# First weights of each weight stage loaded, split and waited for in pieces, in a two-block fp32 model kernel on one core

## The chip, the core and the metric

The kernel runs on one NeuronCore of one Trainium2 chip. The metric is the device time of one launch in microseconds; the time of a kernel is the median of its runs. One core means no exchange between cores and one set of 16 DMA engines for everything.

## What is computed

Two blocks on 1024 tokens of width 1024, all in fp32. The first has a pooling layer and a layer with windowed attention, each followed by a SwiGLU feed-forward; the second mixes a gMLP branch with an RWKV-7 branch. Cut to what the weight stages compute:

```python
def swiglu(h, w_gate_up, w_down):              # D_FF = 2816, twice (f0, f1)
    gate, up = jnp.split(h @ w_gate_up, 2, axis=-1)
    return (jax.nn.silu(gate) * up) @ w_down
# layer 1 of the first block
kv_in = rms_norm(hs, kv_norm)
k = kv_in @ w_k + b_k                          # 128 columns
v = kv_in @ w_v + b_v
q = h @ w_q + b_q                              # 1024 columns; h = rms_norm(hs, ...)
hs = hs + rms_norm(o @ w_o + b_o, ...)         # o: attention over a window of 128
# second block
mod = jax.nn.silu(c) @ w_ada + b_ada           # shift, scale, gate
p = (x * (1 + scale) + shift) @ w_in           # 3*512 columns, then 17*128 columns
out = concatenate([gmlp(p_a), rwkv7(p_b)]) @ w_out
x = layer_norm(ALPHA * x + gate * out, ...)
```

## The kernel before

The program is a chain of stages that run strictly one after another: each stage is a block of its own (`nc.Block()`), at whose end all engines meet, so nothing of a stage is loaded before the one ahead has ended. Activations lie in SBUF across the stages as two fp32r tiles, `b.XH` and `b.XL` (a value rounded and the rest). A weight is treated the same way inside its stage: it lands in `raw`, ScalarE copies it rounded into `wH` (`ACT.Copy`), VectorE subtracts and leaves the rest in `wL`, and TensorE makes three matmuls for each of the 8 chunks of the contraction (`KC = 8`, chunk k): high by high, high by low, low by high.

Seven stages are weight stages, of three kinds.

**Feed-forward, `ffn_stage`, L568: `f0` (1040 tokens in slices of 348, 346, 346) and `f1` (1024 tokens in two slices of 512).** The columns are walked in 22 chunks of 128 (q). For each, `raw[:, 0]` holds the gate columns and `raw[:, 1]` the up columns, 512 KB each. SP issues both (L612, L615). ScalarE splits gate (L643), then up (L645); VectorE follows (L695, L697) and raises `glo` and `ulo`. TensorE waits for `ulo` of the chunk (L759), so for all of gate and up, and then, per slice, makes 24 matmuls for gate and 24 for up (L769 to L771). SP loads the next gate once `glo` says that `raw[:, 0]` is free. GpSimd clears the accumulator `Y` meanwhile (L634).

**Feature-wise projection, `project_features`, L831: `w_q_` (w_k, w_v, then w_q in 8 chunks, 10 in all) and `w_in_b_` (17 chunks).** A chunk is 128 output features, 512 KB, in one of `raws` slots. In `w_q_` every weight is first multiplied by a gain of the norm on VectorE (`gain(m)`, L900), then split (L878, L904), and TensorE waits for the whole chunk (`lo`, L929). The order in each queue is that of the code. SP loads the small vectors (L851), then a chunk, then what the guests want (`guest.sync`). ScalarE waits for the small vectors, runs `guest.scalar`, and only then splits chunk 0. VectorE multiplies chunks 0 and 1 before it splits chunk 0:

```python
                gain(0)
                gain(1)
                split(0)
```

In `w_q_` there are three guests. `AdaGuest` loads `c_2`, takes its silu on ScalarE (L1147, its `guest.scalar`), and adds up `silu(c) @ w_ada` on VectorE, one 1.5 MB row block of `w_ada` for each chunk m (L1135, L1159). `BiasGuest` makes the attention bias: one matmul after chunk 0 (L1101), a copy on VectorE at m = 1 (L1106), and at m = 3 a store of a 3 MB table to HBM (L1084), read back at m = 7. `KeyValueGuest` copies the keys (L1191) and transposes the values from m = 4 on (L1214, L1220). SP runs all their transfers in one queue with the weights.

**Token-wise projection, `project_tokens`, L945: `w_o_` (2 parts of 512 columns), `w_in_a_` (3), `w_out_` (2).** Here weights come in pairs of k, 512 KB each, into `raws` slots (2 in `w_o_`, 3 in the others), four pairs to a part. TensorE waits pair by pair in the first unit of a part (L1046), 6 matmuls behind each wait. Slot reuse ties a load to an earlier split:

```python
                    if i >= raws:
                        sp.wait_ge(s["lo"], i - raws + 1)
```

Right behind the first pair SP loads the stage's `small` rows (L971), in `w_o_` and `w_out_` one broadcast row of 512 KB.

## Time and profile before

| | |
|---|---|
| median of 3 runs | 3048.98 us (3047.99 to 3054.2) |
| profiled execution, its own time | 3055.45 us |
| its span | 3053.7 us |
| granted TensorE clock, mean over the span | 0.946 |
| TensorE matmul busy | 2787.8 us, 91% |
| TensorE weight load busy | 2297.6 us, 75% |
| VectorE, ScalarE, GpSimd busy | 1259.1, 774.0, 305.3 us |
| DMA | 175.51 MB, 17.3% of 16 engines' span |

TensorE carries the time: over nine tenths of the span it runs matmuls, and the other engines are idle more than half of it. What TensorE does not do is concentrated where one stage ends and the next begins. A row of the timeline reads: start in us from the span's start, duration in us, engine, line, operation, tile written and tiles read, shape, and in square brackets how long the engine had been idle and what released it. "SPq" rows are DMAs being issued, not moving.

### The profile page before, as it was taken

To read this page: it belongs to the slowest core of one execution; us is meant where nothing else is said; L and a number is where in the kernel's file an instruction comes from. 1 tells how busy PE (TensorE), PEld (TensorE's weight loads), DVE (VectorE), ACT (ScalarE), POOL (GpSimd) and SP (SyncE) were. 2 spreads that over 40 slices of the span, in tenths; PEclk is the share of its full clock that TensorE was granted. 3 is DMA by queue.
4 is the path that set the end of the run, shared out by engine and by line. 5 is a ranking of instruction groups with operands and counts; after the bars stand their busy time and mean duration, and the time that the engine had idled before them with its cause. 6 is when DMAs were issued, how large, how long until landed. Compare 5 with 4: busy or idle time off the path is not lost. (4 is left out here: it accounts for less than half of the span.)

```text
span 3053.7 us, 45425 instructions
## 1 busy us (share of the span) xinstructions
PE 2787.8 (91%) x18805; PEld 2297.6 (75%) x18805; DVE 1259.1 (41%) x2065; ACT 774.0 (25%) x1468; POOL 305.3 (10%) x256
## 2 busy tenths in 40 slices
PE   9799999999977898979999999996989987999866
PEld 8699999999965655758888888875767853888555
DVE  5333333333342567352333333336233334454546
ACT  6311111211151178242111111112111122222221
POOL 1100000000030034020000000005000001222102
PEclk9899999999998999979999999997999987999978
DMA  3211111111036400331111111113102100000032
GB/s 133 83 42 42 61 42 41 41 56 48 21 120 147 165 2 14 107 115 55 42 41 61 42 41 62 42 56 133 39 21 90 49 12 6 3 3 3 3 117 96
DMA packets 57934, 175.51 MB, mean 57 GB/s; under 512 B 7742, under 2 KB 15455, under 8 KB 56624
## 3 DMA queue, kind: packets, MB, share of 16 engines
q1 hardware_dynamic: 57778, 173.27, 17.3%
q8 instruction: 117, 1.92, 0.3%
q14 instruction: 39, 0.32, 0.0%
HBM read 146.30 MB, written 26.36 MB: 57 GB/s over the span
## 5 line engine op out<-in xcount | busy, mean ns | idle before, releaser
L769 PE MATMUL f0gu<-b1XH,f0w0H 128*128 128x346 f32 (+1 forms) x528 | 170.2, 322 | 13.5 <-DVE f0w0L L697 13.5
L712 DVE TENSOR_TENSOR f1hf<-f1sg,f1gu 128x512 f32<-128x512 f32 x44 | 30.3, 688 | 341.3 <-ACT f1sg L665 341.3
L723 DVE TENSOR_TENSOR Y<-f0dn,Y 128x512 f32<-128x512 f32 (+1 forms) x180 | 124.0, 689 | 113.6 <-PE f0dn L793 112.6
L771 PE MATMUL f0gu<-b1XH,f0w0L 128*128 128x346 f32 (+1 forms) x528 | 170.2, 322 | 0.0
L771 PE MATMUL f0gu<-b1XH,f0w1L 128*128 128x346 f32 (+1 forms) x528 | 169.7, 321 | 0.0
L770 PE MATMUL f0gu<-b1XL,f0w0H 128*128 128x346 f32 (+1 forms) x528 | 169.7, 321 | 0.0
L712 DVE TENSOR_TENSOR f0hf<-f0sg,f0gu 128x346 f32<-128x346 f32 (+1 forms) x66 | 34.1, 517 | 328.8 <-ACT f0sg L665 328.8
L769 PE MATMUL f0gu<-b1XH,f0w1H 128*128 128x346 f32 (+1 forms) x528 | 169.4, 321 | 0.0
L770 PE MATMUL f0gu<-b1XL,f0w1H 128*128 128x346 f32 (+1 forms) x528 | 169.0, 320 | 0.0
L769 PE MATMUL f1gu<-b1XH,f1w0H 128*128 128x512 f32 x352 | 139.2, 396 | 11.7 <-DVE f1w0L L697 11.7
L723 DVE TENSOR_TENSOR Y<-f1dn,Y 128x512 f32<-128x512 f32 x160 | 109.2, 690 | 90.7 <-PE f1dn L793 90.7
L791 PE MATMUL f0dn<-f0dH,f0hH 128*128 128x512 f32 (+1 forms) x360 | 142.4, 396 | 0.0
L792 PE MATMUL f0dn<-f0dL,f0hH 128*128 128x512 f32 (+1 forms) x360 | 142.4, 396 | 0.0
L793 PE MATMUL f0dn<-f0dH,f0hL 128*128 128x512 f32 (+1 forms) x360 | 140.9, 391 | 0.0
L770 PE MATMUL f1gu<-b1XL,f1w0H 128*128 128x512 f32 x352 | 140.0, 398 | 0.0
L771 PE MATMUL f1gu<-b1XH,f1w0L 128*128 128x512 f32 x352 | 139.3, 396 | 0.0
L770 PE MATMUL f1gu<-b1XL,f1w1H 128*128 128x512 f32 x352 | 139.2, 395 | 0.0
L771 PE MATMUL f1gu<-b1XH,f1w1L 128*128 128x512 f32 x352 | 138.4, 393 | 0.0
L769 PE MATMUL f1gu<-b1XH,f1w1H 128*128 128x512 f32 x352 | 138.2, 392 | 0.0
L792 PE MATMUL f1dn<-f1dL,f1hH 128*128 128x512 f32 x320 | 127.2, 397 | 0.0
L793 PE MATMUL f1dn<-f1dH,f1hL 128*128 128x512 f32 x320 | 127.1, 397 | 0.0
L791 PE MATMUL f1dn<-f1dH,f1hH 128*128 128x512 f32 x320 | 127.0, 397 | 0.0
(391 smaller groups left out, 6521.2 us busy)
## 6 DMA issues: line engine op xcount, KB each, us to landing
f0raw<-in_w_gate_up SPq DMA_DIRECT2D x44, 512.0 KB, 5.3
f1raw<-in_w_gate_up SPq DMA_DIRECT2D x44, 512.0 KB, 5.2
residual<-Y SPq DMA_DIRECT2D x32, 512.0 KB, 2.8
Y<-in_w_ada SPq DMA_DIRECT2D x8, 1536.0 KB, 6.3
f0rawd<-in_w_down SPq DMA_DIRECT2D x22, 512.0 KB, 3.6
f1rawd<-in_w_down SPq DMA_DIRECT2D x22, 512.0 KB, 3.6
w_in_b_raw<-in_w_in_b SPq DMA_DIRECT2D x17, 512.0 KB, 3.6
w_in_a_raw<-in_w_in SPq DMA_DIRECT2D x12, 512.0 KB, 4.2
```

The costliest lines, as they stand in the source:

```text
L712: dve.tensor_tensor(hf[:, i, 0:w], sg[:, i, 0:w], gu[:, i, 1, 0:w], ALU.mult).then_inc(s["mul"], 1)
L723: dve.tensor_tensor(y, dn[0:r, (par * ND + i) % 4], y, ALU.add).then_inc(s["acc"], 1)
L769: pe.matmul(o, wH[c][:, j, k], xh, start=(k == 0), stop=False)
L770: pe.matmul(o, wH[c][:, j, k], xl, start=False, stop=False)
L771: last = pe.matmul(o, wL[c][:, j, k], xh, start=False, stop=(k == KC - 1))
L791: pe.matmul(o, hh, wh, start=(n == 0), stop=False)
L792: pe.matmul(o, hh, wl, start=False, stop=False)
L793: last = pe.matmul(o, hl, wh, start=False, stop=(n == len(parts) - 1))
```

## The change

The first weight chunk of every weight stage is issued, split and waited for in pieces. In feed-forwards the first gate chunk and in feature-wise stages the first chunk come as four DMAs of 128 KB (two of the eight k each), with four splits of 256 columns on ScalarE and four on VectorE; TensorE waits for each piece before the 6 matmuls that use it. In token-wise stages the first pair comes as two DMAs of 256 KB. In feed-forwards TensorE waits for up (`ulo`) only before the up half of its first unit. In feature-wise stages ScalarE splits the first chunk before it waits for the small vectors and before `guest.scalar`; VectorE multiplies and splits the first chunk before it multiplies the second; and where the first chunk has no gain (`w_in_b_`) SP issues it ahead of the small vectors. All later counts of the semaphores are shifted by the added pieces.

```diff
 # ffn_stage
                 def gate_up(q, first=False):
-                    if not first:
-                        sp.wait_ge(s["glo"], q)
-                    sp.dma_start(raw[:, 0], gate_src(q)).then_inc(s["rg"], 16)
+                    if first:
+                        for i in range(PIECES):
+                            sp.dma_start(raw[:, 0, 2 * i:2 * i + 2], gate_src(q)[:, 2 * i:2 * i + 2]).then_inc(s_piece[i], 16)
+                    else:
+                        sp.wait_ge(s["glo"], q + PIECES - 1)
+                        sp.dma_start(raw[:, 0], gate_src(q)).then_inc(s["rg"], 16)
...
+                    if first:
+                        for i in range(PIECES):
+                            act.wait_ge(s_piece[i], 16)
+                            act.activation(wH[slot][:, 0, 2 * i:2 * i + 2], raw[:, 0, 2 * i:2 * i + 2], ACT.Copy).then_inc(s["ghi"], 1)
...
-                def split_gate_up(q, slot):
-                    dve.wait_ge(s["ghi"], q + 1)
-                    dve.tensor_tensor(wL[slot][:, 0], raw[:, 0], wH[slot][:, 0].bitcast(f32), ALU.subtract).then_inc(s["glo"], 1)
+                def split_gate_up(q, slot, first=False):
+                    if first:
+                        for i in range(PIECES):
+                            k = slice(2 * i, 2 * i + 2)
+                            dve.wait_ge(s["ghi"], i + 1)
+                            dve.tensor_tensor(wL[slot][:, 0, k], raw[:, 0, k], wH[slot][:, 0, k].bitcast(f32), ALU.subtract).then_inc(s["glo"], 1)
...
-                        pe.wait_ge(s["ulo"], q + 1)
+                        whole = not (first and c == 0)
+                        if whole:
+                            pe.wait_ge(s["ulo"], q + 1)
...
+                                if not whole and n == 0 and j == 1:
+                                    pe.wait_ge(s["ulo"], 1)
                                 for k in range(KC):
+                                    if not whole and n == 0 and j == 0 and k % 2 == 0:
+                                        pe.wait_ge(s["glo"], k // 2 + 1)
 # project_features
+PIECES = KC // 2
...
-                for dst, src in small:
-                    sp.dma_start(dst, src).then_inc(s["small"], 16)
+                if chunks[0][2] is not None:
+                    for dst, src in small:
+                        sp.dma_start(dst, src).then_inc(s["small"], 16)
+                for i in range(PIECES):
+                    sp.dma_start(raw[:, 0, pair(i)], chunks[0][0][:, pair(i)]).then_inc(s_piece[i], 16)
+                if chunks[0][2] is None:
+                    for dst, src in small:
+                        sp.dma_start(dst, src).then_inc(s["small"], 16)
...
-                act.wait_ge(s["small"], 16 * len(small))
-                for guest in guests:
-                    guest.scalar(act)
...
-                split(0)
+                split_first()
+                act.wait_ge(s["small"], 16 * len(small))
+                for guest in guests:
+                    guest.scalar(act)
...
-                gain(0)
+                if chunks[0][2] is not None:
+                    dve.wait_ge(s["small"], 16 * len(small))
+                gain_first()
+                split_first()
+                dve.wait_ge(s["small"], 16 * len(small))
                 gain(1)
-                split(0)
...
-                    pe.wait_ge(s["lo"], m + 1)
+                    if m:
+                        pe.wait_ge(s["lo"], ready(m))
...
                         for k in range(KC):
+                            if u == 0 and k % 2 == 0:
+                                pe.wait_ge(s["lo"], k // 2 + 1)
 # project_tokens
                     if i >= raws:
-                        sp.wait_ge(s["lo"], i - raws + 1)
-                    sp.dma_start(raw[:, i % raws], src[:, k:k + 2, 512 * order[c]:512 * (order[c] + 1)]).then_inc(s[f"r{i % raws}"], 16)
+                        sp.wait_ge(s["lo"], i - raws + 2)
+                    if i == 0:
+                        for j in range(2):
+                            sp.dma_start(raw[:, 0, j], src[:, j, 512 * order[0]:512 * (order[0] + 1)]).then_inc(s[f"k{j}"], 16)
+                    else:
+                        sp.dma_start(raw[:, i % raws], src[:, k:k + 2, 512 * order[c]:512 * (order[c] + 1)]).then_inc(s[f"r{i % raws}"], 16)
...
+                            if u == 0 and k == 0:
+                                pe.wait_ge(s["lo"], 1)
+                            elif t == 0 and (k % 2 == 0 or u == 0 and k == 1):
+                                pe.wait_ge(s["lo"], c * NP + k // 2 + 2)
```

How the instructions stand now. First ScalarE at the start of the `w_q_` stage: `w_q_wH` is the rounded half of the weights, `cs` the silu of `c_2` for `AdaGuest`, and `KT` the keys that come out of chunk 0. Before:

```order
L511 ACTIVATE b1XH<-p1tp 128x8x128 x2
L606 UNCONDITIONAL_BRANCH
L866 UNCONDITIONAL_BRANCH
L1147 ACT_TABLE_LOAD
L1147 ACTIVATE cs<-cc 128x8
L878 ACTIVATE w_q_wH<-w_q_raw 128x1024 x2
L1386 ACTIVATE KT<-w_q_pr,bk 64x512
```

and with the change:

```order
L907 UNCONDITIONAL_BRANCH
L914 ACTIVATE w_q_wH<-w_q_raw 128x256 x4
L1226 ACT_TABLE_LOAD
L1226 ACTIVATE cs<-cc 128x8
L922 ACTIVATE w_q_wH<-w_q_raw 128x1024
L1465 ACTIVATE KT<-w_q_pr,bk 64x512
```

The split of chunk 0 now stands as four instructions ahead of the table load and the silu, and the split of chunk 1 behind them. The same place on VectorE, before:

```order
L900 TENSOR_TENSOR w_q_raw<-w_q_raw,gains_kv 128x1024 x2
L904 TENSOR_TENSOR w_q_wL<-w_q_raw,w_q_wH 128x1024 x2
L900 TENSOR_TENSOR w_q_raw<-w_q_raw,gains_q 128x1024
L904 TENSOR_TENSOR w_q_wL<-w_q_raw,w_q_wH 128x1024
L900 TENSOR_TENSOR w_q_raw<-w_q_raw,gains_q 128x1024
L1106 COPY bias_by_offset<-pb 16x384
```

and with the change:

```order
L946 TENSOR_TENSOR w_q_raw<-w_q_raw,gains_kv 128x256 x4
L951 TENSOR_TENSOR w_q_wL<-w_q_raw,w_q_wH 128x256 x4
L957 TENSOR_TENSOR w_q_raw<-w_q_raw,gains_kv 128x1024
L961 TENSOR_TENSOR w_q_wL<-w_q_raw,w_q_wH 128x1024
L957 TENSOR_TENSOR w_q_raw<-w_q_raw,gains_q 128x1024
```

All four gains of chunk 0 stand ahead of its four splits, and both ahead of the gain of chunk 1. SP's queue at the start of `f0` (`f0raw` is `raw` of the first feed-forward), before:

```order
L612 DMA f0raw<-in_w_gate_up 128x1024
L615 DMA f0raw<-in_w_gate_up 128x1024
L612 DMA f0raw<-in_w_gate_up 128x1024
L615 DMA f0raw<-in_w_gate_up 128x1024
```

and with the change:

```order
L613 DMA f0raw<-in_w_gate_up 128x256 x4
L619 DMA f0raw<-in_w_gate_up 128x1024
L616 DMA f0raw<-in_w_gate_up 128x1024
L619 DMA f0raw<-in_w_gate_up 128x1024
```

The first up chunk is now issued fifth instead of second.

## Rows read from the trace of the kernel before

**Rows 1.** Waits of TensorE: line, waited for; us in total, times, longest.
```profile
PE w_o_pr L1048 <- DVE w_o_wL L1016: 10.8, 3, 9.7
PE w_out_pr L1048 <- DVE w_out_wL L1016: 9.0, 1, 9.0
```

**Rows 2.** Timeline, start of f0.
```profile
102.74 0.34 SPq L612 DMA_DIRECT2D f0raw<-in_w_gate_up  x1
...
107.37 1.06 ACT L643 ACTIVATE f0w0H<-f0raw 128x1024 fp32r<-128x1024 f32 x1 [8.84 <-DMA f0raw<-in_w_gate_up]
...
108.61 1.06 ACT L645 ACTIVATE f0w0H<-f0raw 128x1024 fp32r<-128x1024 f32 x1 [0.18 <-DMA f0raw<-in_w_gate_up]
...
110.98 0.66 PE L769 MATMUL f0gu<-b1XH,f0w0H 128*128 128x348 f32 x1 [13.51 <-DVE f0w0L L697]
```

**Rows 3.** Timeline, start of f1.
```profile
1347.79 0.33 SPq L612 DMA_DIRECT2D f1raw<-in_w_gate_up  x1
...
1351.32 1.06 ACT L643 ACTIVATE f1w0H<-f1raw 128x1024 fp32r<-128x1024 f32 x1 [7.01 <-DMA f1raw<-in_w_gate_up]
...
1354.94 0.80 PE L769 MATMUL f1gu<-b1XH,f1w0H 128*128 128x512 f32 x1 [11.69 <-DVE f1w0L L697]
```

**Rows 4.** Timeline, start of w_q_.
```profile
915.74 0.43 SPq L855 DMA_DIRECT2D w_q_raw<-in_w_k  x1
...
920.20 1.23 DVE L900 TENSOR_TENSOR w_q_raw<-w_q_raw,gains_kv 128x1024 f32<-128x1024 f32 x1 [9.62 <-DMA w_q_raw<-in_w_k]
922.04 1.28 ACT L1147 ACT_TABLE_LOAD   x1 [12.71 <-DMA cc<-in_c]
...
925.99 0.80 PE L937 MATMUL w_q_pr<-b1XH,w_q_wH 128*128 128x512 f32 x1 [17.72 <-DVE w_q_wL L904]
```

**Rows 5.** Timeline, start of w_in_b_.
```profile
2289.27 0.33 SPq L851 DMA_DIRECT2D mu<-in_mu_b  x1
...
2293.57 1.06 ACT L878 ACTIVATE w_in_b_wH<-w_in_b_raw 128x1024 fp32r<-128x1024 f32 x1 [13.36 <-DMA w_in_b_raw<-in_w_in_b]
...
2296.01 0.79 PE L937 MATMUL w_in_b_pr<-b1XH,w_in_b_wH 128*128 128x512 f32 x1 [9.57 <-DVE w_in_b_wL L904]
```

**Rows 6.** Groups by line and shape: count, busy us, mean ns of one, idle before.
```profile
L667 ACT ACTIVATE f0hH<-f0hf 128x348 fp32r<-128x348 f32 x22 | 10.9, 495 | 12.8 <-DVE f0hf L712 12.8
...
L714 DVE TENSOR_TENSOR f0hL<-f0hf,f0hH 128x348 fp32r<-128x348 f32 x22 | 11.5, 522 | 12.3 <-ACT f0hH L667 12.3
```

**Rows 7.** DMA issues of other loads: count, KB each, median us from issue to landing.
```profile
w_o_raw<-in_w_o SPq DMA_DIRECT2D x8, 512.0 KB, 3.4
...
tri<-in_cst SPq DMA_DIRECT2D x1, 128.0 KB, 2.0
```

**Rows 8.** Timeline of w_q_, from the bias table's store to the load it delays.
```profile
946.60 0.70 SPq L1084 DMA_DIRECT2D bias_table<-bias_by_offset  x1
...
989.29 1.23 DVE L900 TENSOR_TENSOR w_q_raw<-w_q_raw,gains_q 128x1024 f32<-128x1024 f32 x1 [28.37 <-DMA w_q_raw<-in_w_q]
```

**Rows 9.** Timeline of w_o_ (second pair lands; fourth pair is used) and of w_in_a_.
```profile
1224.74 1.06 ACT L993 ACTIVATE w_o_wH<-w_o_raw 128x1024 fp32r<-128x1024 f32 x1 [1.50 <-DMA w_o_raw<-in_w_o]
...
1232.91 0.50 PE L1048 MATMUL w_o_pr<-w_o_wH,b1XH 128*128 128x512 f32 x1 [0.86 <-DVE w_o_wL L1016]
...
2129.45 1.06 ACT L993 ACTIVATE w_in_a_wH<-w_in_a_raw 128x1024 fp32r<-128x1024 f32 x1 [7.92 <-DMA w_in_a_raw<-in_w_in]
2130.54 3.88 DVE L1016 TENSOR_TENSOR w_in_a_wL<-w_in_a_raw,w_in_a_wH 128x1024 fp32r<-128x1024 f32 x3 [7.75 <-ACT w_in_a_wH L993]
```

**Rows 10.** TensorE in stretches: window, us, busy (count), granted clock, DMA share, GB/s.
```profile
110.90:114.20 3.30, 3.22 (x11) 0.50 0.83 286
2296.00:2298.80 2.80, 2.79 (x7) 0.50 0.56 101
1224.50:1230.30 5.80, 5.49 (x13) 0.50 0.53 181
```

**Rows 11.** The stretch behind the first of them, all engines: PE, weight load, DVE, ACT, POOL busy.
```profile
114.20:120.30 6.10, 6.10 (x40) 6.10 (x39) 2.45 (x2) 2.62 (x3) 0.00 (x0) 0.99 0.43 117
```

More of the change, by code:

```diff
@@ L589, in ffn_stage @@
             gu = b.ps(early, name + "gu", [P, 2, 2, 512])
+        s_piece = [b.sem(ctx, f"{name}piece{i}") for i in range(PIECES)]
         s = {n: b.sem(ctx, name + n) for n in ("rg", "ru", "rd", "ghi", "uhi", "dhi", "glo", "ulo", "dlo", "unit", "silu", "mul", "hh", "hl", "down", "acc", "zero")}
@@ L679, in step @@
                                 split_last(n)
-                split_gate_up(0, 0, wait_slot=False)
+                split_gate_up(0, 0, wait_slot=False, first=True)
                 step(0, 0, first=True)
@@ L739, in step @@
                         adds(g - 1, 1 - slot)
-                split_gate_up(0, 0)
+                split_gate_up(0, 0, first=True)
                 dve.wait_ge(s["zero"], 1)
@@ L838, in project_features, with ready, landed, pair @@
     gained = [0]
-    for _, _, gain in chunks:
-        gained.append(gained[-1] + (gain is not None))
+    for m, (_, _, gain) in enumerate(chunks):
+        gained.append(gained[-1] + (PIECES if m == 0 else 1) * (gain is not None))
+    def ready(m):
+        return m + PIECES
+    def landed(m):
+        return 16 * (m // raws + (m % raws != 0))
+    def pair(i):
+        return slice(2 * i, 2 * i + 2)
     with b.stage() as ctx:
@@ L846, in project_features @@
         s = {n: b.sem(ctx, name + n) for n in ("r0", "r1", "r2", "small", "gained", "hi", "lo", "unit", "act", "dve")}
+        s_piece = [b.sem(ctx, f"{name}piece{i}") for i in range(PIECES)]
         with b.nc.Block() as block:
@@ L867, in _, with split_first @@
             def _(act):
-                act.wait_ge(s["small"], 16 * len(small))
-                for guest in guests:
-                    guest.scalar(act)
+                def split_first():
+                    for i in range(PIECES):
+                        act.wait_ge(s_piece[i], 16)
+                        if chunks[0][2] is not None:
+                            act.wait_ge(s["gained"], i + 1)
+                        act.activation(wH[:, 0, pair(i)], raw[:, 0, pair(i)], ACT.Copy).then_inc(s["hi"], 1)
                 def split(m):
-                    act.wait_ge(s[f"r{m % raws}"], 16 * (m // raws + 1))
+                    act.wait_ge(s[f"r{m % raws}"], landed(m))
                     if chunks[m][2] is not None:
@@ L893, in _, with gain_first, split_first @@
             def _(dve):
-                dve.wait_ge(s["small"], 16 * len(small))
+                def gain_first():
+                    if chunks[0][2] is not None:
+                        for i in range(PIECES):
+                            g = chunks[0][2][:, pair(i)].rearrange("p (k o) -> p k o", o=1).broadcast_to([P, 2, P])
+                            dve.wait_ge(s_piece[i], 16)
+                            dve.tensor_tensor(raw[:, 0, pair(i)], raw[:, 0, pair(i)], g, ALU.mult).then_inc(s["gained"], 1)
+                def split_first():
+                    for i in range(PIECES):
+                        dve.wait_ge(s["hi"], i + 1)
+                        dve.tensor_tensor(wL[:, 0, pair(i)], raw[:, 0, pair(i)], wH[:, 0, pair(i)].bitcast(f32), ALU.subtract).then_inc(s["lo"], 1)
                 def gain(m):
@@ L928, in _ @@
                         guest.tensor(pe, m)
-                    pe.wait_ge(s["lo"], m + 1)
+                    if m:
+                        pe.wait_ge(s["lo"], ready(m))
                     for u in of[m]:
@@ L956, in project_tokens @@
         pr = b.ps(ctx, name + "pr", [P, 4, 512])
-        s = {n: b.sem(ctx, name + n) for n in ("r0", "r1", "r2", "small", "hi", "lo", "unit", "out")}
+        s = {n: b.sem(ctx, name + n) for n in ("r0", "r1", "r2", "k0", "k1", "small", "hi", "lo", "unit", "out")}
         src = weights.rearrange("(k p) f -> p k f", p=P)
@@ L989, in split @@
                         k = 2 * (i % NP)
-                        act.wait_ge(s[f"r{i % raws}"], 16 * (i // raws + 1))
+                        if i == 0:
+                            for j in range(2):
+                                act.wait_ge(s[f"k{j}"], 16)
+                                act.activation(wH[:, 0, j], raw[:, 0, j], ACT.Copy).then_inc(s["hi"], 1)
+                            continue
+                        act.wait_ge(s[f"r{i % raws}"], 16 * (i // raws + (i % raws != 0)))
                         if c >= slots:
```

28 lines of the change are left out of this document (18 added, 10 removed).

## The prediction

> **What bounds the kernel now.** I read the profile in this order. First the page: TensorE runs matmuls for nine tenths of the span, so a change is worth what it takes from TensorE's idle time or from its slow time. Then TensorE's waits by what it waited for: besides the dozens of small ones each weight stage has one long one, for the low half of its first weights (for `w_o_` and `w_out_` [rows 1]; for the other kinds it is the idle time in brackets in TensorE's rows [rows 2 to 5]). Then the timeline of each stage start. It shows a plain chain with nothing beside it: SP issues a load, it lands, ScalarE copies all of it, VectorE subtracts all of it, TensorE starts. In `f0` the load is issued at 102.74 and the first matmul runs at 110.98 [rows 2], in `f1` 1347.79 and 1354.94 [rows 3], in `w_in_b_` 2289.27 (the small vector goes first) and 2296.01 [rows 5], in `w_q_` 915.74 and 925.99 [rows 4]. Since the stages meet at barriers, whatever a start gains moves all that follows, unless something inside the stage is tied to another clock. Last the granted clock: every start runs first at 0.50, which is 1.2 GHz of the two levels 1.2 and 2.4, for between 2.8 and 5.8 us [rows 10], then at 0.99 [rows 11].
>
> **Prices.** A copy on ScalarE takes 1.06 us for 1024 columns [rows 2] and 0.495 for 348 [rows 6]; on that line 256 columns take 0.42 and 512 take 0.63. A subtraction on VectorE takes 1.23 [rows 4] and 0.522 [rows 6]; on that line 0.43 and 0.69. With some 0.07 us of hand-over (the row of ScalarE at 107.37 to the first matmul of `f0`), the way from a landed quarter to TensorE is 0.42 + 0.43 + 0.07 = **0.92 us**. When a quarter lands no row shows. Bounds: with the whole, if the transfers share their time evenly; or 2.0 us after its issue, as the one lone load of 128 KB with the same 1 KB per partition did, against 3.4 for a lone 512 KB [rows 7]. The two rows are 1.4 us apart, and I take the first quarter to land **1.4 us ahead** of where the whole landed: whatever slowed a whole load over 3.4 at that place slows its first quarter too. The Trainium skill's page DMA: Bandwidth & Descriptors, section Anatomy of one DMA, fits a transfer as about 2.0 us plus its bytes over 436 GB/s; by it a quarter needs 2.3 and the whole 3.2 us, 0.9 us apart, and the sum below would be 1.5 us smaller (0.5 in each of three stages). That is an estimate from that page; the rows decide, and its place would be well inside my range.
>
> **f0.** The whole landed at 107.37 [rows 2], the quarter at 105.97, TensorE starts at 106.89 instead of 110.98: **4.1 us**. Ends: 2.7 (quarter lands at 107.37) and 5.3 (at 104.74). Do the later quarters hold TensorE up? It takes 3.30 us for 11 matmuls at the low clock [rows 10], so 1.8 for the six of a quarter, while the issues follow 0.34 to 0.43 us apart and a split takes 0.43: no. Does up? It is issued three DMAs later, so its landing, at 108.6 at the latest before [rows 2], comes at most some 1.2 us later; 109.8 + 1.06 + 1.23 = 112.1 at worst. The gate half ends at 106.9 + 3.3 + 13 matmuls at 0.153 (40 in 6.10, rows 11) = 112.2. It just fits; up is what is late next if the gate comes earlier than I think. The next gate load waits for the last quarter's `glo`, not for anything later than before; the silu of the first unit and the table it loads come after 48 matmuls and two units are buffered. ScalarE and VectorE spend 0.6 and 0.5 us more on four instructions than on one; only the first of each is on the path.
>
> **f1.** The same: whole at 1351.32 [rows 3], first matmul at 1351.32 - 1.4 + 0.92 = 1350.84 instead of 1354.94: **4.1 us**, ends 2.7 and 4.2. Its gate half takes longer (512 columns a matmul), so up is hidden.
>
> **w_q_.** Two things leave the path here. ScalarE waited for `c_2`, which is issued behind the weights, until 922.04, loaded a table for 1.28 us and took the silu before it split chunk 0, though VectorE had multiplied that chunk at 920.20 to 921.43 [rows 4]. And VectorE multiplied chunk 1 before it subtracted for chunk 0. Now the last quarter's gain is the gate, as all four gains stand ahead of the four splits. The last quarter lands with the whole, 920.20; gain 0.43, first subtraction 0.43 (the copies are done by then), hand-overs: TensorE at 921.1 instead of 925.99, **4.9 us**. Ends: 3.5, if the three added issues (0.46 each) push the landing back in full; 5.9, if the last quarter lands 2.0 after its own issue. Does it reach the stage's end? TensorE idles once more here, behind a load that lands at 989.29, 42.7 us after the bias table's store is issued at 946.60 [rows 8]; that store stands behind VectorE's copy, which stands behind the split of chunk 2, which ScalarE makes after it has emptied chunk 0. So the store hangs on the end of TensorE's chunk 0 and moves with it, and so do the loads behind it. The guests' loads are issued 1.4 us later, but the accumulation of `w_ada` starts only after that copy. I take all 4.9.
>
> **w_in_b_.** The weights now go ahead of the small vector, 0.38 us earlier, and in quarters: whole at 2293.57 [rows 5], so 2293.57 - 0.38 - 1.4 + 0.92 = 2292.7 instead of 2296.01: **3.3 us**, ends 1.5 (quarter no earlier than the whole) and 3.8.
>
> **w_in_a_.** Three pairs are in flight at once; they were split one after another on VectorE, 3.88 us from 2130.54 [rows 9]. The start moves by about 1.9 us, but TensorE then waits for the second pair, whose landing is untouched. What stays is that the slot of the first pair is free earlier: the second half lands with the whole, 2129.45, + 0.63 + 0.69 = 2130.8 instead of 2131.8, so the fourth pair's load, its split and TensorE's last two steps of the unit come **1.0 us** earlier. Ends 0 and 1.9.
>
> **w_o_, w_out_.** The start of 512 columns a half moves by some 2 us, but in `w_o_` the second pair lands only at 1224.74, behind the 512 KB broadcast row, and TensorE's last wait of the unit, 0.86 us at 1232.91 [rows 9], goes back to it over the slot it frees. The change issues that pair one DMA later. **Zero** in each; ends -1.2 and +0.6, where the loss is TensorE standing still inside its slow stretch and so staying slow for a part of the unit that it did fast.
>
> **Sum.** 4.1 + 4.1 + 4.9 + 3.3 + 1.0 = **17.4 us**. The profiled execution's own 3055.45 would be 3038.1; it lies 6.5 over the median of the runs, so against that median it is 3048.98 - 17.4 = **3031.6 us**.
>
> **Rivals.** A measurement of this kernel tells about 0.2%, 6.1 us, from no change.
>
> *Quarters land with the whole.* For: in `w_q_` and `f0` the whole took 4.5 and 4.6 us against a lone 3.4, so something is shared. Against: one SP queue, issues in turn. The lower ends: 2.7 + 2.7 + 3.5 + 1.5 = 10.4, **3038.6**. 14%.
>
> *w_q_ gives its gain back* at the load behind the bias table, if that load is held by something that does not move. For: 42.7 us is far over any other landing. Against: the chain above. 17.4 - 4.9 = 12.5, **3036.5**. 12%.
>
> *The transfers queue up in full*, 2.0 us each [rows 7], one behind another. Then the quarters land 2, 4, 6 and 8 us after the first issue. In `f0` up would land 3.4 behind, at 114.1, and be split at 116.5, where its matmuls stood at 110.98 + 5.3 = 116.3: nothing gained. In `f1` up is ready at 1361.5, and its matmuls stood some 8 us behind 1354.94: 1.5 gained. `w_q_`: last quarter 923.7, TensorE 924.6, 1.4 gained. `w_in_b_`: 3.3 stays, its last quarter at 2297.3 is not needed before. Sum about 6, **3043**. Against: gate and up, two loads 0.4 us apart, were both there by 108.6. 5%. The Trainium skill's page DMA: Bandwidth & Descriptors, section Bandwidth, speaks for this one: it says to batch to 1 MiB or more, and the change cuts 512 KB into 128.
>
> *Slower: the low clock lasts longer.* Place: the first unit of each of the seven stages, which now starts on a quarter and waits again. Price: at 0.50 the matmuls take twice their time, so each added us at the low level costs 0.5. To end 6.1 us slower it must eat 17.4 + 6.1 = 23.5 us, 47 us more at the low level, 6.7 in each start, where the longest whole stretch, which has such a wait in it, is 5.8 [rows 10]. It would give **3055 or more**. 2%. The Trainium skill's page Perfetto Trace Analysis, section Matmul Optimizations, asks for matmuls back to back in batches, since the engine scales its power by use; that speaks for this rival.
>
> That the change does not do what it says I exclude from the order of the instructions.
>
> **Numbers.** My forecast has 67%, the rivals 14, 12, 5 and 2. The lower ends of all terms with -1.2 in two stages give 8.0, so 3041; the upper ends 5.3 + 4.2 + 5.9 + 3.8 + 1.9 + 0.6 + 0.6 = 22.3, so 3027. The length of the slow stretch, 2.8 to 5.8 us, differs from start to start by chance and moves either end by 1 to 2 us. Range 3025 to 3042: it takes in the first two rivals. Faster by over 0.2%: 67 + 14 + 12 = 93%; within 0.2%: 5%; slower: 2%.
>
> **What would show it.** In the timeline after: first matmul 4.1 us after the first issue in `f0` (was 8.2), 3.1 in `f1` (was 7.2), 5.4 in `w_q_` (was 10.3), 3.4 in `w_in_b_` (was 6.7); no idle time of TensorE before up's matmuls; the bias table's store some 5 us earlier against the stage's first issue and 42.7 us from it to the load behind; `w_o_`'s and `w_out_`'s waits cut into two or three with the same sum of idle time plus slow time. It is wrong if a quarter lands later than the whole did, if TensorE waits for up by over 1 us, or if the time from a stage's first issue to its end shrinks by less than its start did.

## The result and the profile after

| | before | changed |
|---|---|---|
| median of 10 runs each | 3054.49 us (3047.99 to 3058.26) | 3042.29 us (3037.44 to 3045.58) |
| ratio, 95% interval | | 0.9963 [0.9953, 0.9973] |
| profiled execution: span | 3053.7 us | 3043.2 us |
| mean granted TensorE clock | 0.946 | 0.948 |

The change is faster, by 0.37%, 11.3 us by the ratio, and the forecast had 17.4: the sign was right, the size was not. 3042.29 lies just outside the range; the ten runs of before have a median 5.5 us over that of the three shown first, and against them a gain of 17.4 would have been 3037.1. Stage by stage, from one stage's first DMA issue to the next one's, against the profile of before (in brackets the change made once more, where the ratio was 0.9970; the differences are taken between starts rounded to 0.1 us, so a last digit can be off by one):

| stage | before | changed | difference | forecast |
|---|---|---|---|---|
| f0 | 810.8 | 806.7 (807.2) | -4.1 | -4.1 |
| w_q_ and attention | 303.6 | 300.6 (300.7) | -3.0 | -4.9 |
| w_o_ | 130.7 | 130.3 (129.9) | -0.4 | 0 |
| f1 | 777.9 | 772.8 (772.8) | -5.1 | -4.1 |
| w_in_a_ | 163.6 | 166.0 (165.8) | **+2.4** | -1.0 |
| w_in_b_ | 201.1 | 199.4 (197.9) | -1.7 | -3.3 |
| recurrence | 439.6 | 437.8 (438.9) | -1.8 | 0 |
| w_out_ to the end | 123.7 | 128.0 (126.6) | **+4.3** | 0 |

The pool stage ahead of them took 102.7 and 101.6 us. Two stages became longer, both token-wise. First the starts that went well. Timeline of the changed kernel, `f0` and then `f1`:

```profile
101.61 1.76 SPq L613 DMA_DIRECT2D f0raw<-in_w_gate_up  x4
...
104.03 0.76 ACT L649 ACTIVATE f0w0H<-f0raw 128x256 fp32r<-128x256 f32 x2 [6.63 <-DMA f0raw<-in_w_gate_up]
...
107.91 1.06 ACT L654 ACTIVATE f0w0H<-f0raw 128x1024 fp32r<-128x1024 f32 x1 [1.49 <-DMA f0raw<-in_w_gate_up]
...
104.96 0.66 PE L790 MATMUL f0gu<-b1XH,f0w0H 128*128 128x348 f32 x1 [8.62 <-DVE f0w0L L707]
...
1339.17 1.76 SPq L613 DMA_DIRECT2D f1raw<-in_w_gate_up  x4
...
1342.33 0.80 PE L790 MATMUL f1gu<-b1XH,f1w0H 128*128 128x512 f32 x1 [7.84 <-DVE f1w0L L707]
```

The first quarter lands 2.4 us after its issue and TensorE starts 0.93 us after that: 3.35 us behind the first issue in `f0` where it was 8.24 [rows 2], 3.16 in `f1` where it was 7.15 [rows 3]. In `f0` the start thus moved by 4.9 us and the stage by only 4.1: TensorE then ran 4.6 us at 1.2 GHz, before 3.4. In `f1` the start moved by 4.0 and the stage by 5.1: there it ran 2.9 us at 1.2 GHz, before 5.3. Up now lands 6.3 us after the first issue; before it was there by 5.9 in `f0` and by 4.8 in `f1`. Timeline, `w_q_` and then `w_in_b_`:

```profile
909.13 0.42 SPq L886 DMA_DIRECT2D bv<-in_b_v  x1
909.60 1.49 SPq L886 DMA_DIRECT2D gains_q<-in_gains_q  x1
...
911.60 1.97 SPq L888 DMA_DIRECT2D w_q_raw<-in_w_k  x4
...
915.23 1.27 DVE L946 TENSOR_TENSOR w_q_raw<-w_q_raw,gains_kv 128x256 f32<-128x256 f32 x3 [0.90 <-DMA w_q_raw<-in_w_k]
...
916.88 0.80 PE L1000 MATMUL w_q_pr<-b1XH,w_q_wH 128*128 128x512 f32 x1 [14.10 <-DVE w_q_wL L951]
...
937.96 0.69 SPq L1163 DMA_DIRECT2D bias_table<-bias_by_offset  x1
...
980.19 1.23 DVE L957 TENSOR_TENSOR w_q_raw<-w_q_raw,gains_q 128x1024 f32<-128x1024 f32 x1 [29.46 <-DMA w_q_raw<-in_w_q]
...
2277.98 1.75 SPq L888 DMA_DIRECT2D w_in_b_raw<-in_w_in_b  x4
...
2281.20 0.79 PE L1000 MATMUL w_in_b_pr<-b1XH,w_in_b_wH 128*128 128x512 f32 x1 [6.19 <-DVE w_in_b_wL L951]
```

In `w_q_` TensorE starts 5.28 us behind the first weight load's issue (10.25 before, [rows 4]), as forecast, but SP's issue of one small vector ahead of the weights took 1.49 us where the others take 0.43, so the weights were issued 1.06 us later than the change alone would have it. From the bias table's store to the load behind it are 42.2 us (42.7, [rows 8]): the chain moved with the start. Now the token-wise stages, `w_in_a_` and then `w_out_`:

```profile
2112.04 0.81 SPq L1033 DMA_DIRECT2D w_in_a_raw<-in_w_in  x2
...
2114.75 1.26 ACT L1060 ACTIVATE w_in_a_wH<-w_in_a_raw 128x512 fp32r<-128x512 f32 x2 [7.13 <-DMA w_in_a_raw<-in_w_in]
2118.66 1.06 ACT L1065 ACTIVATE w_in_a_wH<-w_in_a_raw 128x1024 fp32r<-128x1024 f32 x1 [2.65 <-DMA w_in_a_raw<-in_w_in]
...
2116.16 0.80 PE L1127 MATMUL w_in_a_pr<-w_in_a_wH,b1XH 128*128 128x512 f32 x1 [9.60 <-DVE w_in_a_wL L1090]
...
2121.03 0.80 PE L1127 MATMUL w_in_a_pr<-w_in_a_wH,b1XH 128*128 128x512 f32 x1 [1.94 <-DVE w_in_a_wL L1093]
...
2915.21 0.81 SPq L1033 DMA_DIRECT2D w_out_raw<-in_w_out  x2
...
2924.46 1.06 ACT L1065 ACTIVATE w_out_wH<-w_out_raw 128x1024 fp32r<-128x1024 f32 x1 [4.31 <-DMA w_out_raw<-in_w_out]
...
2926.83 0.80 PE L1127 MATMUL w_out_pr<-w_out_wH,b3XH 128*128 128x512 f32 x1 [4.25 <-DVE w_out_wL L1093]
```

The first matmul comes 4.1 and 4.0 us behind the first issue, 2.0 and 2.6 earlier than before. The second pair, which the change does not touch, lands 6.6 us behind it (before 5.1), in `w_out_` 9.3 (before 7.1), and TensorE stands still for 1.94 and 4.25 us after its first six matmuls. The landings of the kernel before, first issue and ScalarE's copy of the second pair in each of the two stages:

```profile
2125.67 0.38 SPq L968 DMA_DIRECT2D w_in_a_raw<-in_w_in  x1
...
2130.80 1.06 ACT L993 ACTIVATE w_in_a_wH<-w_in_a_raw 128x1024 fp32r<-128x1024 f32 x1 [0.29 <-DMA w_in_a_raw<-in_w_in]
...
2930.04 0.38 SPq L968 DMA_DIRECT2D w_out_raw<-in_w_out  x1
...
2937.13 1.06 ACT L993 ACTIVATE w_out_wH<-w_out_raw 128x1024 fp32r<-128x1024 f32 x1 [1.79 <-DMA w_out_raw<-in_w_out]
```

Waits of TensorE, total, times, longest, as in [rows 1]:

```profile
PE w_out_pr L1127 <- DVE w_out_wL L1090: 6.4, 1, 6.4
...
PE w_out_pr L1127 <- DVE w_out_wL L1093: 4.2, 1, 4.2
```

In `w_out_` 9.0 us became 6.4 + 4.2 = 10.6, and the 4.2 lie inside the stretch at the low clock. These are those stretches at six starts, to be held against the 2.8 to 5.8 us of [rows 10] (columns as there):

```profile
104.90:109.70 4.80, 4.74 (x17) 4.74 (x18) 1.82 (x5) 1.82 (x3) 4.80 (x1) 0.51 0.68 200
1214.70:1222.20 7.50, 6.07 (x13) 4.26 (x14) 3.11 (x4) 2.11 (x2) 0.00 (x0) 0.50 0.52 186
1342.30:1345.40 3.10, 3.07 (x8) 2.44 (x9) 1.15 (x3) 0.79 (x2) 3.10 (x1) 0.53 0.75 189
2116.10:2126.70 10.60, 8.60 (x19) 6.28 (x20) 4.31 (x5) 3.17 (x3) 0.00 (x0) 0.50 0.78 257
2281.20:2287.30 6.10, 6.10 (x14) 4.78 (x15) 2.27 (x4) 1.81 (x3) 0.00 (x0) 0.50 0.82 247
2919.20:2932.50 13.30, 8.97 (x20) 6.19 (x21) 5.49 (x5) 4.86 (x5) 0.00 (x0) 0.50 0.69 230
```

At the four starts where nothing interrupts TensorE (`f0`, `f1`, `w_in_b_`, and `w_q_` with 5.1 us) the low stretch is 2.9 to 6.1 us long, then the clock is at the full 2.4 GHz. In `w_in_a_` 19 matmuls ran at 1.2 GHz against 7 before, in `w_out_` 19 against 8. One follows the other after 0.43 us instead of 0.23, so twelve more cost 2.4 us and eleven more 2.2. The sums nearly close: `w_in_a_` starts 2.0 earlier, waits 1.9 and loses 2.4, together +2.3 of the measured +2.4; `w_out_` starts 2.6 earlier, waits 4.25 and loses 2.2, together +3.9 of +4.3.

### The profile page after: what moved, and what is told of

Read it like the earlier page. It is cut to its first block and busy times, and to the rows that moved or that the text cites. A ratio compares the mean times of both kernels' runs of the same rounds, so it can differ in the third digit from the quotient of the medians.

```text
span 3043.2 us, 45563 instructions
## 1 busy us (share of the span) xinstructions
PE 2791.6 (92%) x18805; PEld 2301.7 (76%) x18805; DVE 1260.7 (41%) x2083; ACT 776.8 (26%) x1483; POOL 305.7 (10%) x256
## 5 line engine op out<-in xcount | busy, mean ns | idle before, releaser
L738 DVE TENSOR_TENSOR Y<-f0dn,Y 128x512 f32<-128x512 f32 (+1 forms) x180 | 124.0, 689 | 113.6 <-PE f0dn L814 112.7
L791 PE MATMUL f1gu<-b1XL,f1w1H 128*128 128x512 f32 x352 | 139.2, 395 | 0.0
L792 PE MATMUL f1gu<-b1XH,f1w1L 128*128 128x512 f32 x352 | 138.4, 393 | 0.0
L812 PE MATMUL f1dn<-f1dH,f1hH 128*128 128x512 f32 x320 | 126.6, 396 | 0.0
L813 PE MATMUL f1dn<-f1dL,f1hH 128*128 128x512 f32 x320 | 126.6, 396 | 0.0
```

The costliest lines, as they stand in the source:

```text
L738: dve.tensor_tensor(y, dn[0:r, (par * ND + i) % 4], y, ALU.add).then_inc(s["acc"], 1)
L791: pe.matmul(o, wH[c][:, j, k], xl, start=False, stop=False)
L792: last = pe.matmul(o, wL[c][:, j, k], xh, start=False, stop=(k == KC - 1))
L812: pe.matmul(o, hh, wh, start=(n == 0), stop=False)
L813: pe.matmul(o, hh, wl, start=False, stop=False)
```

## The experiments

Three theories stood at the start. **A**: TensorE waits for the second pair inside its slow stretch, and the slow stretch grows. **B**: the second pair lands later because the first load is cut. **C**: the token-wise lengths are chance. All kernels were timed in five rounds beside the kernel before on the same chip.

**The change again** (no edit).

> The changed kernel once more, for a second profile of each stage start and a ratio on the same chip as the three beside it. The stage lengths of the first pair of profiles (from a stage's first issue to the next one's) were, changed less before: f0 -4.1, w_q_ with attention -3.0, w_o_ -0.4, f1 -5.1, w_in_a_ +2.4, w_in_b_ with the recurrence -3.6, w_out_ +4.3 us. Theory A (TensorE waits for the second pair inside its slow stretch, and the slow stretch grows): w_in_a_ and w_out_ show again a slow stretch of 10 us or more from the first matmul, and a wait of 2 to 5 us in it. Theory C (chance of the clock and of the landings): one or both are back at their lengths of before. Ratio 0.995 to 0.998.

3037.6 us, ratio 0.9970 [0.9957, 0.9982]. In `w_in_a_` again a slow stretch of 10.8 us with a wait of 1.87 in it. In `w_out_` the wait is there again, 4.33 us, but the slow stretch came in two parts, as the windows show (columns as in [rows 11]):

```profile
2913.30:2916.90 3.60, 3.10 (x6) 1.66 (x6) 0.70 (x2) 0.63 (x1) 0.00 (x0) 0.50 0.86 295
2916.90:2920.40 3.50, 0.00 (x0) 0.00 (x0) 0.89 (x1) 1.72 (x2) 0.00 (x0) 0.99 0.69 258
2920.40:2923.80 3.40, 3.01 (x7) 2.43 (x8) 2.79 (x3) 1.45 (x2) 0.00 (x0) 0.50 0.46 159
```

The granted clock was at 2.4 GHz while TensorE stood still and low again when it went on: 13 slow matmuls instead of 19, and the stage took 126.6 us instead of 128.0. Both stages are longer than before a second time, so it is not chance; how long the slow stretch gets partly is.

**Token-wise part left out, and token-wise part alone.** `project_tokens` taken from the other kernel:

```diff
-    s = {n: ... for n in ("r0", "r1", "r2", "k0", "k1", "small", "hi", "lo", "unit", "out")}
+    s = {n: ... for n in ("r0", "r1", "r2", "small", "hi", "lo", "unit", "out")}
...
-                    if i == 0:
-                        for j in range(2):
-                            sp.dma_start(raw[:, 0, j], ...).then_inc(s[f"k{j}"], 16)
-                    else:
-                        sp.dma_start(raw[:, i % raws], ...)
+                    sp.dma_start(raw[:, i % raws], ...)
```

> Pieces in feed-forwards and feature-wise stages only; the three token-wise stages as before the change. Theories A and B (the loss lies in the token-wise stages): w_in_a_ and w_out_ are back at 163.6 and 123.7 us, and the kernel is 15 to 18 us faster than before, ratio 0.994 to 0.995, some 6 us under the full change. Theory C: the same as the full change within 3 us.

> Halves in the three token-wise stages only, all else as before the change. Theories A and B: slower than before by 5 to 7 us (ratio 1.0015 to 1.0025), with w_in_a_ and w_out_ longer and w_o_ even. Theory C: within 2 us of before, or faster by the 1 us that the prediction gave.

Without it 3035.36 us, 0.9962 [0.9949, 0.9976]; alone 3056.85 us, 1.0029 [1.0018, 1.0041], 8.8 us slower than before. `w_in_a_` takes 164.0 and 166.1 us, `w_out_` 124.0 and 126.7. The token-wise part costs time: alone it cost more than the 5 to 7 us expected (its profile shows 5.5 in `w_in_a_` and `w_out_`). How much in the whole change is less sure. Without it 15 to 18 us had been expected and the ratio gives 11.6; the kernel is 2.2 us under the repeated change, which theory C would have allowed as well, and the two intervals overlap. The stages decide here: those of the repeated change are 1.8, 2.6 and 1.2 us longer in `w_in_a_`, `w_out_` and `w_o_`.

**The pair loaded whole, split and waited for in halves.**

```diff
                     if i == 0:
-                        for j in range(2):
-                            sp.dma_start(raw[:, 0, j], src[:, j, ...]).then_inc(s[f"k{j}"], 16)
+                        sp.dma_start(raw[:, 0], src[:, 0:2, ...]).then_inc(s["k0"], 16)
...
-                                act.wait_ge(s[f"k{j}"], 16)
+                                act.wait_ge(s["k0"], 16)
```

> The full change, but in token-wise stages the first pair comes as one load of 512 KB again; the splits and TensorE's waits stay in halves. Theory B (the second pair lands later because the first is cut in two: 6.6 against 5.1 us after the stage's first issue in w_in_a_, 9.3 against 7.1 in w_out_): the second pair lands again 5.1 and 7.1 us after, and 4 us or more of the loss are gone. Theory A alone: TensorE still starts about 0.9 us before the whole would let it, waits for the second pair in its slow stretch, and the slow stretch is still over 6 us; 2 us at most come back.

3034.01 us, 0.9963 [0.9950, 0.9977]. The second pair lands at 5.2 and 7.2 us again instead of 6.6 and 9.3, TensorE does not wait in `w_in_a_` (163.1 us) and 1.07 us in `w_out_` (125.5). So B holds: it is the cut of the load, not of the split, that delays the next one. A holds beside it: in `w_out_`, with that short wait, the slow stretch is 8.8 us long and the stage still 1.5 us longer than with the pair whole. Between the kernels 3.6 us came back, where B had been expected to bring 4 or more.

**The feed-forward part alone** (`ffn_stage` of the changed kernel in the one before).

> The kernel before with the feed-forward part of the change alone. If the parts add up, f0 is 3.5 to 4.1 us shorter than before and f1 4.3 to 5.1 (first TensorE matmul 3 to 4 us after the stage's first issue), all other stages as before: 8 to 9 us in all, ratio 0.9970. The rest of what the change without its token-wise part gained (0.9962) would then be the feature-wise stages', w_q_ and w_in_b_. If the feed-forwards' gain in the profiles were in part the length of the low-clock stretch by chance (f1: 5.3 us before, 3.1 after), f1 gains 3 us and the ratio is 0.998.

3047.92 us, 0.9978 [0.9968, 0.9989], 6.7 us by the ratio where 8 to 9 had been expected (3.2 between the medians); in the profile `f0` -4.1, `f1` -4.0. Against the 0.9962 without the token-wise part some 5 us are left for the feature-wise stages, where 8.2 had been forecast.

**Dummy matmuls ahead of the first wait in the token-wise stages** of the whole change; they write a bank that nobody reads:

```diff
             def _(pe):
+                for _ in range(9):
+                    pe.matmul(pr[:, 3], b.XH[:, 0, 0:P], b.XH[:, 0, 0:512], start=True, stop=True)
                 for c in range(parts):
```

> The whole change, and nine matmuls of 512 columns into an unused bank ahead of the first wait in each token-wise stage (w_o_, w_in_a_, w_out_), where TensorE is idle for 4 to 6 us. They change TensorE's clock and nothing in the transfers. Both theories expect the second pair to land where the change has it (6.7 and 9.3 us after the stage's first issue in w_in_a_ and w_out_). Theory A (the wait inside the low-clock stretch makes the low clock last) expects that the matmuls before and after the wait run at full clock or soon do, the stages taking 163.5 to 164.5 and 125 to 126 us instead of 166.0 and 128.0, the ratio 0.9950. Theory B alone (only the later landing costs, the clock nothing) expects 166 and 128 still and the ratio of the change, 0.9967. A third: the wait of 3 us brings the low clock back, so that the stages stay long with two low stretches.

3044.99 us, 0.9972 [0.9961, 0.9982], `w_in_a_` 166.5, `w_out_` 128.0 us: nothing gained. The timeline and two windows of `w_in_a_` show the third possibility:

```profile
2114.04 4.18 PE L1116 MATMUL w_in_a_pr<-b1XH 128*128 128x512 f32 x9 [5.51 <-PEq L161]
...
2119.82 0.40 PE L1131 MATMUL w_in_a_pr<-w_in_a_wH,b1XL 128*128 128x512 f32 x1
2123.32 0.80 PE L1129 MATMUL w_in_a_pr<-w_in_a_wH,b1XH 128*128 128x512 f32 x1 [3.10 <-DVE w_in_a_wL L1093]
```

```profile
2123.30:2129.40 6.10, 6.08 (x14) 4.84 (x15) 2.45 (x2) 1.12 (x2) 0.00 (x0) 0.50 0.73 231
2129.40:2135.00 5.60, 5.60 (x25) 4.51 (x24) 0.00 (x0) 1.88 (x2) 0.00 (x0) 0.99 0.09 33
```

The clock had risen (successive matmuls 0.23 us apart before 2119.82), TensorE waited 3.10 us, and a second whole slow stretch of 6.1 us followed. Here a wait cost more than itself: 14 matmuls at half speed, 3 us. That is A, in a sharper form: such a wait can bring a slow stretch of its own. That it always does is not so, as the next runs show.

**Dummies at all seven starts, with and without the cut loads** (as above, with counts by stage).

> The change without its token-wise part, and matmuls of 512 columns into an unused bank at the start of every weight stage, as many as fit at the low clock into TensorE's idle time there (7 in f0, f1 and w_in_b_, 20 in w_q_, 16 in w_o_, 13 in w_in_a_ and w_out_). In the profile of that kernel without them the low stretches at the seven starts are 4.5, 5.3, 3.4, 4.4, 5.7, 5.3 and 4.8 us, 33 us together, of which half is lost. If the dummies take over the low stretch, up to 16 us are gained over it, less where a wait lies between them and the first weights: ratio 0.991 to 0.993. If the low clock starts again with the first real matmul, or the landing decides, the ratio stays at 0.9962.

> The kernel before, with no load cut, and such matmuls at the start of each weight stage (16 in f0, 12 in f1, 24 in w_q_, 16 in w_o_, 13 in the others). The low stretches at the seven starts are 28.8 us together, so 10 to 14 us are to be had if the dummies take them over, ratio 0.9955 to 0.9965: as much as the change brings, with no transfer touched. If the clock is not what the dummies change, ratio 1.000. If both this and the change's gain hold, the run before this one has the sum of the two.

> The change without its token-wise part and with dummy matmuls at every weight stage's start as in e7, but so many that no gap is left before the first weights: 29 in w_o_, 26 in w_in_a_, 20 in w_out_ (16, 13, 13 in e7, which left gaps of 3.15, 3.06 and 1.74 us), 23 in w_q_, 11 in w_in_b_, 8 and 7 in f0 and f1. If the clock falls back in a gap, w_o_ takes 127 to 128 us instead of 129.6, w_in_a_ 162 to 163 instead of 164.7, w_out_ 123 still, and the ratio is 0.9935 to 0.9945 (e7: 0.9950). If the gaps cost nothing, the ratio is 0.9950 or, where the dummies run over, 0.9955.

With the cuts (tokens whole) 3037.17 us, 0.9950 [0.9937, 0.9963]; with more dummies 3033.49, 0.9949 [0.9936, 0.9962]; on the kernel before 3050.55, 1.0000 [0.9991, 1.0009]. The last had its dummies end too early in the four stages that wait for 1024 columns. In its `f0` a pause of 2.08 us lies between them and the first weights, and the clock is low again; in `w_in_b_` of the first of the three the pause is 1.21 us, and it is not. Nor is it behind a pause of 3.06 us in that kernel's `w_in_a_`:

```profile
96.24 6.19 PE L757 MATMUL f0gu<-b1XH 128*128 128x512 f32 x16 [5.31 <-PEq L161]
104.50 0.65 PE L772 MATMUL f0gu<-b1XH,f0w0H 128*128 128x348 f32 x1 [2.08 <-DVE f0w0L L697]
```

```profile
2274.75 0.50 PE L1005 MATMUL w_in_b_pr<-b1XH,w_in_b_wH 128*128 128x512 f32 x1 [1.21 <-DVE w_in_b_wL L954]
2275.09 0.39 PE L1006 MATMUL w_in_b_pr<-b1XL,w_in_b_wH 128*128 128x512 f32 x1
```

```profile
2114.59 0.50 PE L1118 MATMUL w_in_a_pr<-w_in_a_wH,b1XH 128*128 128x512 f32 x1 [3.06 <-DVE w_in_a_wL L1084]
2114.93 0.40 PE L1119 MATMUL w_in_a_pr<-w_in_a_wL,b1XH 128*128 128x512 f32 x1
```

In `w_in_b_` of the kernel with more dummies a pause of 1.86 us was followed, 1.1 us after its end, by 3.4 us of low clock. So from the length of a pause alone the clock behind it cannot be told here.

Even where little pause was left, much less came than half of the slow stretches (12 to 16 us expected, about 4 seen between ratios whose intervals overlap; on the kernel before, `w_in_a_` and `w_out_` with pauses of 0.50 and 1.40 us took 163.5 and 123.5 us, no less than without dummies): a TensorE that is fast at once meets the next load, 0.83 us for up in `f0`, 1.5 in `w_in_a_`, 1.25 in `w_out_`. Part of the low clock's cost was hidden behind loads. The longer dummies did not do what was expected of them, neither in the ratio (0.9935 to 0.9945 expected) nor in `w_in_a_` (163.6 us, 162 to 163 expected) and `w_o_` (128.9, 127 to 128 expected). In these two they ran on after the weights were ready: the first weight matmul came 8.65 and 8.20 us behind the stage's first issue, against 6.26 and 6.33 with no dummies, so the later start took back what the clock gave.

**What in the cut delays the next load?** Three variants of the whole change, in the token-wise stages only: the second pair issued after the first piece has landed; the second piece issued by ScalarE; every load cut.

```diff
                     else:
+                        if i == 1:
+                            sp.wait_ge(s["k0"], 16)
```
```diff
-                        for j in range(2):
-                            sp.dma_start(raw[:, 0, j], src[:, j, ...]).then_inc(s[f"k{j}"], 16)
+                        sp.dma_start(raw[:, 0, 0], src[:, 0, ...]).then_inc(s["k0"], 16)
...
+                act.dma_start(raw[:, 0, 1], src[:, 1, ...]).then_inc(s["k1"], 16)
```
```diff
-                        sp.dma_start(raw[:, i % raws], src[:, k:k + 2, ...]).then_inc(s[f"r{i % raws}"], 16)
+                        for j in range(2):
+                            sp.dma_start(raw[:, i % raws, j], src[:, k + j, ...]).then_inc(s[f"r{i % raws}"], 16)
...
-                        act.wait_ge(s[f"r{i % raws}"], 16 * (i // raws + (i % raws != 0)))
+                        act.wait_ge(s[f"r{i % raws}"], 32 * (i // raws + (i % raws != 0)))
```

> The whole change, but in the token-wise stages the second pair's load is issued only when the first piece has landed, 2.7 us after the stage's first issue instead of 0.9. In every run with the first load cut the bytes moved fall to 140 to 215 GB/s from 2.5 to 4.5 us after the first issue (400 GB/s with the load whole). If that comes of the big loads queueing behind two small ones, the second pair lands no later than in the change (6.7 and 9.3 us in w_in_a_ and w_out_), sooner if anything, and the rate afterwards is 400 GB/s at once. If the dip is a pause that follows cut loads whatever is queued, or each load takes its 3.8 us from its issue, the second pair lands at 6.5 to 7.5 in w_in_a_. If the later landing were a matter of issue time alone, it lands 1.8 us later than in the change, at 8.5, and the stage is 1.8 us longer than its 166 us.

> The whole change, but in the token-wise stages the second 256 KB piece is issued by ScalarE into its own queue, the first and all others by SyncE. If the dip comes of two short loads in one queue, it goes: the second pair lands at 5.2 to 5.7 us in w_in_a_ (whole: 5.1 to 5.2, change 6.7), the stage takes 163 to 164 us instead of 166, w_out_ 124 to 125.5 instead of 128, ratio 0.9960. If it comes of pieces of 256 KB as such, in whatever queue, the dip, the landing at 6.7 and the stages of 166 and 128 us stay, ratio 0.9967.

> The whole change, and in the token-wise stages every load in two halves of 256 KB, not the first alone. If each cut load costs the ones behind it 0.7 to 1.5 us (the dip comes again with every pair), the third and fourth pair of w_in_a_ land 1 to 4 us later than in the change, its first 10 us move under 1.9 MB (change 2.1, before 2.2), and the stages are 168 us and more. If the dip comes where a load of 512 KB stands behind the pieces, and not with pieces alone, there is none, the first 10 us move 2.2 MB, the second pair lands at 5.1 to 5.7 us, and w_in_a_ takes 163 to 164 us.

| | ratio | second pair lands, w_in_a_ / w_out_ | stage, w_in_a_ / w_out_ |
|---|---|---|---|
| before | 1 | 5.1 / 7.1 | 163.6 / 123.7 |
| changed | 0.9963 | 6.6 / 9.3 | 166.0 / 128.0 |
| second pair issued late | 0.9966 [0.9953, 0.9978] | 6.4 / 7.6 | 164.5 / 125.9 |
| second piece by ScalarE | 0.9952 [0.9939, 0.9965] | 5.1 / 7.4 | 162.9 / 125.6 |
| all loads cut | 0.9959 [0.9946, 0.9972] | 5.6 / 9.0 | 163.0 / 128.0 |

Landings are us from the stage's first issue to ScalarE's first copy of that pair. The windows (last two columns DMA share and GB/s) show what lies behind: of `w_in_a_`, 2 to 5 us after the first issue, the kernel before, the changed one, and the one with ScalarE's queue:

```profile
2127.70:2128.70 1.00, 0.00 (x0) 0.00 (x0) 0.00 (x0) 0.00 (x0) 0.00 (x0) 0.50 1.00 375
2128.70:2129.70 1.00, 0.00 (x0) 0.00 (x0) 0.00 (x0) 0.25 (x1) 0.00 (x0) 0.50 1.04 401
2129.70:2130.70 1.00, 0.00 (x0) 0.00 (x0) 0.16 (x1) 0.81 (x1) 0.00 (x0) 0.50 1.04 387
```
```profile
2114.00:2115.00 1.00, 0.00 (x0) 0.00 (x0) 0.00 (x0) 0.25 (x1) 0.00 (x0) 0.50 0.96 359
2115.00:2116.00 1.00, 0.00 (x0) 0.00 (x0) 0.59 (x1) 1.00 (x2) 0.00 (x0) 0.50 0.59 186
2116.00:2117.00 1.00, 0.84 (x2) 0.75 (x3) 0.74 (x2) 0.01 (x1) 0.00 (x0) 0.50 0.68 172
```
```profile
2107.70:2108.70 1.00, 0.00 (x0) 0.00 (x0) 0.00 (x0) 0.00 (x0) 0.00 (x0) 0.50 0.99 354
2108.70:2109.70 1.00, 0.00 (x0) 0.00 (x0) 0.00 (x0) 0.44 (x1) 0.00 (x0) 0.50 1.05 406
2109.70:2110.70 1.00, 0.04 (x1) 0.04 (x1) 0.78 (x2) 0.71 (x2) 0.00 (x0) 0.50 1.06 410
```

Behind the two pieces the rate falls from 359 GB/s to 186 and 172, for two us; the bytes and their row length are the same. With the pieces in two queues it stays at 400. Issued 1.7 us later, the second pair lands 0.2 us sooner in `w_in_a_` and 1.6 in `w_out_`, so its delay was no matter of issue time; that a load takes 3.8 us from its own issue would fit the 6.4 as well (issued at 2.6), but not the 7.6 in `w_out_` (issued at 2.5). With all loads cut the dip nearly goes in `w_in_a_` (264 GB/s at the lowest in windows of 1 us) but not in `w_out_`, where the 512 KB gate row is still one load and stands right behind the pieces. So one reading fits `w_in_a_` and `w_out_`: a large load queued behind small ones on the same queue is slow. It is argued from these landings; that the size of the load behind matters, and not the number in the queue, rests on the run with all loads cut. In `w_o_` the effect is weaker: the second pair lands 6.7 to 7.6 us behind the first issue in the profiles with the pair whole, 7.4 to 8.7 with it cut on one queue. Why the queue does that, no run here tells.

**A late find in `w_q_`.** With all token-wise loads cut, which touches nothing there, `w_q_` and attention took 297.5 us, not 300.6. Its small vector was issued like the others:

```profile
904.40 0.43 SPq L886 DMA_DIRECT2D gains_q<-in_gains_q  x1
...
905.35 1.97 SPq L888 DMA_DIRECT2D w_q_raw<-in_w_k  x4
```

One issue of 1.5 to 1.8 us is there in eight of ten profiles with `w_q_` in quarters; in the two without it the stage takes 297.5 and 297.8 (the latter with dummies). Of the profiles with whole loads one of four has such an issue, of 1.11 us. What holds SP there is open. It also accounts for only a part of the 3.1 us. In the two kernels with dummies at this start the stage took 298.8 us with the long issue and 297.8 without: 1.0 us. In the run of 297.5 us the low stretch was besides 2.9 us long instead of 5.1, which is worth 1.1.

## Why the prediction missed

- **Prices right, f0 and f1 right in the number.** 0.93 us from the landed quarter to TensorE (0.92 forecast); 4.1 and 5.1 us in the profile, 4.1 and 4.0 in the kernel with that part alone. In `f0` two misses met: the quarter landed 2.2 us ahead of the whole and not 1.4, and 0.8 us of the start's gain was lost again, with a low stretch 1.2 us longer. In `f1` 1.2 of the 5.1 us are a low stretch that was 2.4 us shorter. The first quarter landed 2.4 us after its issue in `f0`, 2.2 in `f1`, and 3.2 in `f0` of the repeated change. The Trainium skill's page DMA: Bandwidth & Descriptors, section Anatomy of one DMA — SWDGE (gpsimd) path, has a fit to loads that GpSimd issues, by which an estimate is 2.3 us. For these loads of SyncE the first two agree with it and the third does not.
- **w_q_: the chain was right, the term mis-sized.** The way through the store moved as said. 3.0 us came of 4.9, with one long issue that took 1.06 us off the start; the two runs without one show 6.1 and 5.8, the first with a short low stretch, the second with dummies. Against the stage's first issue TensorE started 3.9 us earlier, and its last weight matmul came 3.8 earlier; 0.8 were lost in the attention behind, 139.2 us instead of 138.4. That part took 139.0 in the kernel with the feed-forward part alone too, so it is not the doing of `w_q_`'s quarters, and its cause is open.
- **w_in_b_: mis-sized.** The start gained 3.5 us, the stage 1.7 (1.7 to 3.3 in the runs without dummies there): its slow stretch took 6.1 us instead of 2.9. In two of the eight profiles with this chunk cut and no dummies it took 2.9 us, and there the stage gained 3.2 and 3.3, as forecast; in the other six it took 5.4 to 6.1. With the chunk whole it took 2.9, 3.1 and 5.2, so how much of this is chance stays open.
- **w_in_a_, w_o_, w_out_: the step that failed** is "TensorE then waits for the second pair, whose landing is untouched", and with it the 1.0 and the two zeros. The landing is 1.5 and 2.1 us later. The loss by "TensorE standing still inside its slow stretch" was seen, but only as 1.2 us a stage and for two of the three; in `w_in_a_` and `w_out_` the longer slow stretch cost 2.4 and 2.2 us, on top of the waits of 1.9 and 4.25 for the later landing.
- **The rivals.** The one for the slower side had the mechanism, and in `w_in_a_` and `w_out_` even the size (7.4 and 9.3 us more at the low level, the waits in it counted, 6.7 named); it was wrong in giving it to all seven starts, as quarters, whose next piece is there in time, make no wait. The Trainium skill's page Perfetto Trace Analysis, section Matmul Optimizations, asks for matmuls back to back in batches. The trace agrees in those two stages, with 10.6 and 13.3 us at 1.2 GHz; the pause of 3.06 us that left the clock at 2.4 GHz shows that not every gap costs this. Quarters that land with the whole, and a gain given back behind the bias table, are refuted by the 2.4 and the 42.2 us. Transfers that queue up in full came as a dip of two us, not as 2 us for each.
- **The sum.** In the pair of profiles 10.5 us came of 17.4. Short fell the token-wise stages by 7.3 (+6.3 for -1.0), `w_q_` by 1.9, `w_in_b_` by 1.6, together 10.8; over the forecast came `f1` by 1.0, the recurrence by 1.8 and the pool stage by 1.1, 3.9 together. The last two no step explains; repeats of unchanged stages differ by as much (recurrence 437.0 to 441.4, pool stage 95.6 to 102.7). The range kept only 3.4 us for the token-wise stages.

Left untried: quarters in two queues in the feed-forward and feature-wise stages, where up also lands later behind them, and that together with dummies. The lowest ratios, 0.9949 and 0.9952, overlap the change's own interval in part, so neither of these kernels is shown to beat it.

## What to carry to other kernels

Cut a load for an early start only where the work that the first piece allows lasts until the next piece is ready; else TensorE's wait moves into its slow stretch and can make it longer. Look at what is queued behind the pieces: a big load behind two small ones on one queue came 1.5 to 2.1 us later, and the second piece on another engine's queue avoided that where nothing else stood there. A start's gain is read at the stage's end, not at its first matmul.
